# Hyena transform at half-bin frequencies: each block of 256 tokens folded into a sum and a difference of 128

### What does this kernel compute?

```python
def long_conv_bidir(u, h_fwd, h_bwd):
    """y[i] = sum_j h_fwd[j] u[i-j] + sum_{j>=1} h_bwd[j] u[i+j], via FFT of size 2L."""
    length = u.shape[1]
    kern = jnp.concatenate([h_fwd, jnp.zeros_like(h_fwd[:1]), jnp.flip(h_bwd[1:], 0)], 0)
    u_f = jnp.fft.rfft(u.astype(jnp.float32), n=2 * length, axis=1)
    k_f = jnp.fft.rfft(kern, n=2 * length, axis=0)
    return jnp.fft.irfft(u_f * k_f[None], n=2 * length, axis=1)[:, :length]

def hyena_mix(z, conv_w, conv_b, h_fwd, h_bwd, d_skip):
    z = dwconv_centred(z, conv_w, conv_b)
    x0, x1, v = jnp.split(z, 3, axis=-1)
    w = x1 * v
    return x0 * (long_conv_bidir(w, h_fwd, h_bwd).astype(w.dtype) + d_skip * w)
```

### Which lines change?

Each block of 256 values is folded: element n and element 255 - n are added and subtracted, which gives two tiles of 128. At frequencies k + 1/2 (instead of k) and with the phase taken from the block's middle, the real part of a spectrum needs one of the two tiles and the imaginary part the other. So a token block takes 4 products of `three` instead of 8, and a lag block too. The two lag blocks that belong to one output block are both multiplied by TensorE into the same PSUM bank, so that VectorE's signed add goes away, and there is no ninth filter group; there are four filter rows instead of five. GpSimd folds the filter values in the first stage and `w` in the third. VectorE subtracts the two real products in the Hyena stage, GpSimd adds once where it added and subtracted.

```diff
...
@@ -76,24 +79,14 @@
     f["deltas"] = np.abs(np.linspace(math.log(1e-2) / 0.3, math.log(1e-2) / 1.5, 512))[None]
 
 
-    n = np.arange(OWN)
-    fr = np.arange(OWN)
-    th = 2 * np.pi * np.outer(n, fr) / NPT
+    w = 2 * np.pi * (np.arange(OWN) + 0.5) / NPT
+    alternating = (-1.0) ** np.arange(OWN)
+    th = np.outer(np.arange(P) - (OWN - 1) / 2, w)
     re, im = np.cos(th), -np.sin(th)
-    nyq = (-1.0) ** n
-    i0 = im[:, :P].copy()
-    i0[:, 0] = nyq
-    a0 = re[:, :P].copy()
-    a0[:, 0] = nyq
-    b0 = im[:, :P].copy()
-    b0[:, 0] = 0
-    fwd = np.stack([re[:, :P], re[:, P:], i0, im[:, P:], a0, b0], 1)
-    f["dft"] = fwd.reshape(2, P, 6, P).transpose(1, 0, 2, 3)
-    inv = np.concatenate([2 * np.cos(th).T, -2 * np.sin(th).T], 0) / NPT
-    inv[0] = 1.0 / NPT
-    inv[OWN] = nyq / NPT
+    f["dft"] = np.stack([re, im, -alternating * im, alternating * re], 1).reshape(P, 8, P)
+    th = np.outer(w, np.arange(OWN) - (OWN - 1))
+    inv = np.concatenate([np.cos(th), -np.sin(th)], 0) * 2 / NPT
     f["idft"] = inv.reshape(4, P, OWN).transpose(1, 0, 2)
-    f["sign"] = ((-1.0) ** np.arange(P))[:, None]
     f["halo"] = np.tile([[float(core > 0), float(core < NCORES - 1)]], (P, 1))
     f["own_hot"] = np.tile(np.eye(NCORES)[core][None], (P, 1))
     f["ident"] = np.eye(P)
...
@@ -342,6 +337,15 @@
             def lag_tile(s):
 
                 return s // 2 + PAIR * (s % 2)
+
+            def block_tiles(o):
+
+                return (16, 17) if o == 2 * FOLDS else (4 * (o // 2) + o % 2, 4 * (o // 2) + o % 2 + 2)
+
+            def lag_block(o):
+                return NLAG - 1 if o == 2 * FOLDS else o // 2 + FOLDS * (o % 2)
+            HALF = {block_tiles(o)[h]: (o, h) for o in range(NLAG) for h in range(2)}
+            SECOND = [[o for o in range(NLAG) if block_tiles(o)[1] % FRING == r] for r in range(FRING)]
 
             def window(s):
                 s = s % NWIN
@@ -452,14 +456,25 @@
                 def _(pool):
                     g = nc.gpsimd
                     st = pool_steps.on(pool)
-                    for s in range(NFT):
-                        f = lag_tile(s)
-                        pool.wait_ge(filt_done, s + 1)
-                        if f % 2 == 0 and f < NFT - 2:
-                            st(g.tensor_tensor(filt[0:1, s % FRING, :], filt[0:1, s % FRING, :], skip[:, f // 2, :], ALU.add))
-                        pool.dma_start(filt_dram[f], filt[:, s % FRING, :]).then_inc(filt_out[s % FRING], 16)
-                    for s in range(FRING):
-                        pool.wait_ge(filt_out[s], 16 * len(range(s, NFT, FRING)))
+                    pool.wait_ge(hid_done, 6)
+                    for o in range(NLAG):
+                        s, z = block_tiles(o)
+                        f = lag_block(o)
+                        one, two, total = filt[:, s % FRING, :], filt[:, z % FRING, :], arg[:, o % 2 * 512:o % 2 * 512 + 512]
+                        pool.wait_ge(filt_done, z + 1)
+                        if f < NLAG - 1:
+                            st(g.tensor_tensor(one[0:1, :], one[0:1, :], skip[:, f, :], ALU.add))
+                        after(pool, sum_out[o % 2], 16 * (o // 2))
+                        g.tensor_tensor(total, one, two, ALU.add).then_inc(fold_sum, 1)
+                        pool.wait_ge(fold_sum, o + 1)
+                        pool.dma_start(filt_dram[2 * f], total).then_inc(sum_out[o % 2], 16)
+                        g.tensor_tensor(two, one, two, ALU.subtract).then_inc(fold_done, 1)
+                        pool.wait_ge(fold_done, o + 1)
+                        pool.dma_start(filt_dram[2 * f + 1], two).then_inc(filt_out[z % FRING], 16)
+                    for r in range(FRING):
+                        after(pool, filt_out[r], 16 * len(SECOND[r]))
+                    for r in range(2):
+                        pool.wait_ge(sum_out[r], 16 * len(range(r, NLAG, 2)))
 
                 @block.tensor
                 def _(pe):
...
@@ -564,7 +579,12 @@
                         dve.wait_ge(gen_mm, s + 1)
                         dve.wait_ge(win_done, s + 1)
 
-                        after(dve, filt_out[s % FRING], 16 * (s // FRING))
+                        if s >= FRING:
+                            o, h = HALF[s - FRING]
+                            if h == 0:
+                                dve.wait_ge(fold_done, o + 1)
+                            else:
+                                dve.wait_ge(filt_out[s % FRING], 16 * (SECOND[s % FRING].index(o) + 1))
                         v.tensor_tensor(filt[:, s % FRING, :], pa[:, s % 4, :], window(s), ALU.mult).then_inc(filt_done, 1)
 
                     def split(u):
...
@@ -1325,8 +1343,15 @@
                             if q == NCH:
                                 pool.wait_ge(row_in[0], 96)
 
-                            after(pool, wt_mm, 2 * (q - NCH - 1))
-                            g.tensor_tensor(wx[:, q % 2, j // 2, :], cb[:, (i - 1) % 4, :], cb[:, i % 4, :], ALU.mult).then_inc(prd_done, 1)
+                            n = q - NCH
+                            after(pool, fold_done, 2 * n)
+                            g.tensor_tensor(wx[:, 0, j // 2, :], cb[:, (i - 1) % 4, :], cb[:, i % 4, :], ALU.mult).then_inc(prd_done, 1)
+                            if j == NW - 1:
+                                pool.wait_ge(prd_done, NB * (n + 1))
+                                after(pool, wt_mm, 2 * n)
+                                first, second = wx[:, 0, :, 0:P], wx[:, 0, :, CO - 1:P - 1:-1]
+                                g.tensor_tensor(wx[:, 1, :, 0:P], first, second, ALU.add).then_inc(fold_done, 1)
+                                g.tensor_tensor(wx[:, 1, :, P:CO], first, second, ALU.subtract).then_inc(fold_done, 1)
                         elif what == "input":
                             t, i = n
                             pool.wait_ge(gate_read, 2 * SEGS * (t + 1))
@@ -1374,11 +1399,11 @@
                                 mm.then_inc(gate_mm, 1)
                         elif what == "turn":
                             q, i = divmod(n, 2)
-                            pe.wait_ge(prd_done, NB * (q + 1))
+                            pe.wait_ge(fold_done, n + 1)
 
                             after(pe, wsl_done, n)
                             for t in range(NB):
-                                mm = pe.transpose(pw[:, t * P:(t + 1) * P], wx[:, q % 2, t, i * P:(i + 1) * P], ident[:, :])
+                                mm = pe.transpose(pw[:, t * P:(t + 1) * P], wx[:, 1, t, i * P:(i + 1) * P], ident[:, :])
                             mm.then_inc(wt_mm, 1)
 
                 @block.scalar
@@ -1606,16 +1631,15 @@
 
 
         with ExitStack() as cx:
-            R0, R1, I0, I1, A0, B0 = range(6)
-            FILTER_ROWS = (R0, R1, A0, B0, I1)
-            H_A, H_A0, H_B = slice(0, 2), 2, slice(3, 5)
+            FILTER_ROWS = [((0, 0), (1, 4)), ((0, 1), (1, 5)), ((1, 2), (0, 6)), ((1, 3), (0, 7))]
+            REAL, IMAG = slice(0, 2), slice(2, 4)
             NM = len(FILTER_ROWS)
-            HR, NPR = 3, 5
+            HR, NPR, GR = 3, 4, 6
             raw = lag_tiles
-            gh = sb(cx, "gh", [P, 4, 512], F32R)
-            gl = sb(cx, "gl", [P, 4, 512], F32R)
-            tabh = sb(cx, "tabh", [P, 2 * 6 * P], F32R)
-            tabl = sb(cx, "tabl", [P, 2 * 6 * P], F32R)
+            gh = sb(cx, "gh", [P, GR, 512], F32R)
+            gl = sb(cx, "gl", [P, GR, 512], F32R)
+            tabh = sb(cx, "tabh", [P, D], F32R)
+            tabl = sb(cx, "tabl", [P, D], F32R)
             itab = tab[:, 0:4 * OWN]
             ith = sb(cx, "ith", [P, 4, OWN], F32R)
             itl = sb(cx, "itl", [P, 4, OWN], F32R)
...
@@ -1683,18 +1707,14 @@
                         g.tensor_tensor(yl[:, b, :, :], src[:, :, :], yh[:, b, :, :].bitcast(F32), ALU.subtract).then_inc(yl_done, 1)
                     for j in range(NCORES):
                         p = prods[j % 2]
-                        if j < NCORES - 1:
-                            pool.wait_ge(prod_done, NPR * j + 2)
-                            if j == 0:
-                                g.tensor_tensor(yr, p[0], p[1], ALU.subtract).then_inc(yr_done, 1)
-                            else:
-                                pool.wait_ge(yr_done, j)
-                                st(g.tensor_tensor(yr, yr, p[0], ALU.add))
-                                g.tensor_tensor(yr, yr, p[1], ALU.subtract).then_inc(yr_done, 1)
+                        if 0 < j < NCORES - 1:
+                            pool.wait_ge(minus_done, j)
+                            pool.wait_ge(yr_done, j)
+                            g.tensor_tensor(yr, yr, p[0], ALU.add).then_inc(yr_done, 1)
                         if j == NCORES - 1:
                             for e in range(0, EARLY, 2):
                                 low_branch(pool, g, e, wl_pool)
-                        pool.wait_ge(prod_done, NPR * j + 5)
```

(115 more changed lines are left out.)

### What did one profiled run look like?

The page is one execution under the profiler, slowest core; times in us unless marked ns, Lnnn a source line. Parts: engine busy times, 40 slices in busy tenths (PEclk is TensorE's granted clock), DMA queues, the critical chain, the costliest instruction groups (busy, mean ns, idle before and its releaser), DMA issues. The chain is left out here.

```text
span 1058.2 us, 16276 instructions; the slowest of 8 cores (1039.1 to 1058.2 us)
## 1 busy us (share of the span) xinstructions
PE 910.0 (86%) x5970; PEld 790.7 (75%) x5970; DVE 639.5 (60%) x1129; ACT 521.5 (49%) x1013; POOL 467.5 (44%) x329
## 2 busy tenths in 40 slices
PE   4587889799899999798998889889899679996795
PEld 1237878678788889688997889879878568775784
DVE  4745981863844434153753774946836748988586
ACT  5535854643656566233556737447366153332451
POOL 0344221240432517344442753925726225777592
PEclk9757989989999999899999999989989889998998
DMA  8946653643656535679562243322410345540571
GB/s 253 353 157 199 191 180 105 199 154 100 186 173 193 186 113 177 213 212 313 157 167 65 71 130 121 90 74 97 128 54 21 127 156 189 193 156 1 144 259 40
DMA packets 89596, 161.30 MB, mean 152 GB/s; under 512 B 9640, under 2 KB 53482, under 8 KB 88365
## 3 DMA queue, kind: packets, MB, share of 16 engines
q1 hardware_dynamic: 87790, 154.50, 46.1%
q0 software_dynamic: 1728, 5.77, 1.4%
HBM read 127.74 MB, written 32.51 MB: 151 GB/s over the span
## 5 line engine op out<-in xcount | busy, mean ns | idle before, releaser
L172 PE MATMUL pb<-uh,wh 128*128 128x260 f32 x768 | 227.5, 296 | 10.3 <-POOL ul L1320 6.8
L174 PE MATMUL pb<-uh,wl 128*128 128x260 f32 x768 | 221.5, 288 | 0.0
L173 PE MATMUL pb<-ul,wh 128*128 128x260 f32 x768 | 221.2, 288 | 0.0
L172 PE MATMUL pp<-uh,wh 128*128 128x256 f32 (+2 forms) x544 | 176.2, 324 | 14.4 <-DVE wl L953 11.1
L173 PE MATMUL pp<-ul,wh 128*128 128x256 f32 (+2 forms) x544 | 170.9, 314 | 0.0
L174 PE MATMUL pp<-uh,wl 128*128 128x256 f32 (+2 forms) x544 | 170.7, 314 | 0.0
L172 PEld LDWEIGHTS pb<-uh,wh 128*128 128x128 f32 x768 | 149.2, 194 | 15.3 <-DVE wl L1468 9.9
L173 PEld LDWEIGHTS pb<-ul,wh 128*128 128x128 f32 x768 | 150.0, 195 | 0.6 <-issue 0.2
L174 PEld LDWEIGHTS pb<-uh,wl 128*128 128x128 f32 x768 | 149.3, 194 | 0.0
L770 POOL TENSOR_TENSOR wl<-wide,wh 128x1024 fp32r<-128x1024 f32 x28 | 67.1, 2396 | 178.5 <-ACT wh L863 178.5
L1320 POOL TENSOR_TENSOR ul<-ur,uh 128x260 fp32r<-128x260 f32 x120 | 106.2, 909 | 83.9 <-ACT uh L1402 60.7
(11 more groups left out here) (276 smaller groups left out, 1958.6 us busy)
## 6 DMA issues: line engine op xcount, KB each, us to landing
wide<-in_w_in SPq DMA_DIRECT2D x58, 512.0 KB, 5.4
ur<-u_dram SPq DMA_DIRECT2D x60, 260.0 KB, 3.6
wm<-in_w_mod SPq DMA_DIRECT2D x8, 1024.0 KB, 11.0
wide<-in_x SPq DMA_DIRECT2D x16, 512.0 KB, 5.1
u_dram<-tok SPq DMA_DIRECT2D x32, 256.0 KB, 3.1
bm<-in_bias SPq DMA_DIRECT2D x8, 768.0 KB, 6.3
wide<-in_near SPq DMA_DIRECT2D x10, 512.0 KB, 7.0
wide<-in_lru_gate SPq DMA_DIRECT2D x8, 640.0 KB, 5.5
```

The costliest lines, as they stand in the source:

```text
L172: pe.matmul(bank, wh, xh, start=first, stop=False)
L173: pe.matmul(bank, wh, xl, start=False, stop=False)
L174: return pe.matmul(bank, wl, xh, start=False, stop=last)
```

### What were the times without the change?

| | before |
|---|---|
| time, median of 3 runs | 1057.67 us (1057.54 to 1059.07) |
| the profiled execution's own time | 1060.09 us |
| span of its slowest core (core 2) | 1058.2 us |
| PE, PEld busy | 910.0, 790.7 us |
| DVE, ACT, POOL busy | 639.5, 521.5, 467.5 us |
| first stage (0 to 84 us): PE, DVE, ACT, POOL busy | 48.21, 45.30, 39.32, 21.19 us |
| third stage (434 to 846 us): the same | 360.35, 244.08, 207.72, 201.44 us |
| Hyena transforms (852 to 964 us): the same | 108.57, 87.01, 36.28, 70.55 us |
| Hyena end and inverse (964 to 986 us): the same | 13.34, 17.20, 5.84, 9.28 us |

### What was expected?

TensorE was taken to bound the Hyena transforms, and VectorE after the change. 1057.7 - 32 (transforms) + 4 (first stage) + 8 (third stage) + 3 (tail) gave about 1040 us; range 1024 to 1052 us, 8 times in 10.

### Faster or slower?

Run time went up by 2.1%.

The changed kernel takes 1079.34 us (median of 4 runs, 1075.18 to 1089.79) against 1058.37 us (4 runs) for the one before: a ratio of 1.0208, 95% interval 1.0133 to 1.0283. The kernel is about 21 us slower, with 174 fewer matmuls of 512 columns.

The account below looks back on a forecast made before the run.

Parts of the forecast that it names:

- the change moves the limit of the transforms from TensorE to VectorE: Hyena transforms: TensorE would need only 8.7 us a block, 70 us in all; VectorE then sets the limit, about 9.1 us.
- The price of a low part: Hyena transforms: each of VectorE's two low parts a block takes 1.53 us, as measured while GpSimd was working.
- The 4 us for a first filter group at the low clock: Hyena transforms: 4 us for the first filter group at TensorE's low clock, on top of 76 us for the blocks.
- I take 9.5 us a block: Hyena transforms: token spectra wait until four products free their banks; 76 us, with 4 us 80 instead of 112.
- about 4 us before the stage can end: First stage: after the last window tile GpSimd still does two folds and what it is behind, about 4 us lost.
- The price of a fold: First and third stages: one fold on GpSimd takes 1.36 us.
- what it is behind: First stage: GpSimd's backlog at the last window tile, counted with two folds of 1.36 us in about 4 us.
- about 8 us: Third stage: 16 folds on GpSimd; TensorE's five waits, 16.4 us, each grow by a fold or more, with the end turns.
- The tail: Hyena tail: the low part of branch tile 1 now comes behind the last sum, about 3 us lost.
- A way to a slower kernel: VectorE and GpSimd hold one another up, 13.5 us a block; 16 turns wait 22 us; about 1083 us, slower chance 0.05.

### Why was the prediction wrong?

The prediction was 1040 us, a gain of 18 us; the kernel became 21 us slower (ratio 1.0208, 1.0133 to 1.0283). The main cause is the work that the change gives to GpSimd: its folds lengthen the first stage by 16.4 us and the third, with the stretch behind it, by 15.6 us, 32 us in all, while the Hyena transforms, where 32 us were to be won, won only 14 us because their filter tiles were loaded a block too late. By the medians of the stretches, 37 us lie between the forecast's terms and the result: 18 in the Hyena transforms, 12.4 in the first stage, 7.6 in the third and behind it, and 1.3 in stretches without a term, less 2.3 in the tail. With the filter fold alone left out the first stage took 81.7 us and not 99.9, and the kernel was 16.5 us faster. With the token fold alone left out the third stage and the stretch behind it were 14.6 us shorter. With the loads alone moved a block ahead the Hyena transforms took 84.1 us and not 98.2. With all three edits the kernel ran 42.3 us faster than the changed one, at 0.9808 of the kernel before. These differences of whole times carry 10 to 12 us either way; the stretches, read from the profiles, are what the account rests on.

**Right only for a kernel whose tiles come in time: the change moves the limit of the transforms from TensorE to VectorE.** The prediction said 9.5 us a block, set by VectorE, and 80 us in all. In the kernel as it was changed, VectorE's first products started 11.8 us apart on average (893.6 to 976.1 us). With the loads a block earlier they started 9.0 to 9.6 us apart and the stage took 84.1 us. The price of a low part was a little low: 1.53 us was taken, 1.87 us measured (14 of them), 1.63 us with the loads earlier. VectorE's pace includes waiting for GpSimd: two low parts (VectorE's subtractions with two inputs from SBUF) took 5.66 us together while GpSimd added, and four took 2.49 us while it was idle. The 4 us for a first filter group at the low clock were more than enough: the first 12 of its 24 matmuls took 5.2 us from start to start where 12 at 0.23 us take 2.8, and the kernel before pays a part of that too. The Trainium skill, GPSIMD Engine Reference, section Key points, says that GpSimd shares its SBUF interfaces with VectorE and gets in the way of VectorE's instructions with two SBUF inputs; the trace agrees. The products, which read one operand from PSUM, stayed at 1.21 us.

**The step that failed most, by 18 us: "I take 9.5 us a block" in the Hyena transforms, from busy times alone.** It reckoned what each engine does and not when its operands come. The removed ninth filter group had also been the head start of the loads. Without it, the load of the tiles that ScalarE takes after filter group j was issued only when TensorE had ended token block j (902.46 us behind 901.51 us), and ScalarE could take them 5.6 us later, at 908.06 us; ScalarE waited 55.5 us for such tiles, and with it the copies of spectra that were already there. The gain was 14 us and not 32; with the loads a block earlier it was 28. The Trainium skill, PSUM — Partial Sum Buffer, section Engine vs sequencer instructions, says that ScalarE's queue is strictly first in, first out; the trace agrees, as the four copies begin only behind the late casts (909.26 us behind 908.06 us). The code showed all of this: the order list without its first entry, the loads still at 2n+4, and ScalarE reading six ahead where it had read four.

**The step that failed in the first stage: "about 4 us before the stage can end"; it was 16.4 us.** The price of a fold was nearly right (1.36 us taken, 1.27 us measured). What was missed is the chain: on GpSimd a block is a skip row, a sum and a difference of about 1.3 us each and two stores of 0.56 us, with 0.3 us ahead of each store, 5.6 us in all, eight blocks like this and one without the skip row. VectorE had delivered the last tile at 82.0 us, GpSimd ended at 93.1 us. The prediction looked only at the work behind the last tile and put hardly more than a microsecond on "what it is behind" (two folds of 1.36 us are 2.7 of its 4). VectorE was held up as well, 9.9 us in three waits, since its tile slots came free late: in the kernel before it had ended its last tile at 75.3 us.

**The step that was mis-sized in the third stage: "about 8 us"; it was 15.6 us.** The mechanism was right: TensorE's five waits for GpSimd grew from 16.4 to 26.5 us. A fold took 1.73 to 1.78 us on average, not 1.36, and a wait grew by 2.0 us, which makes 10.1 us of the 15.6. The rest goes with a lower clock of the stage: 0.92 to 0.94 where the kernel before had 0.92 to 0.96, and PE busy for about 360 us in the median core where it had been about 355, with the same matmuls. Without the fold both went back: the clock to 0.93 to 0.96, the stage to 390.8 us. That the longer waits lower the clock isn't shown, though: with the filter fold left out and the token fold kept, six cores had only 0.87 to 0.88 in this stage (PE busy for 369 to 375 us), with waits of 22 to 23 us, and the stage took as long as ever, 405.8 us. Waits and clock can't be told apart by these runs.

**The tail: 3 us were taken, 0.7 us measured.** Little came of the low part of a branch tile that moved behind the last sum.

**The range.** The prediction gave 1024 to 1052 us, and the kernel took 1079. A way to a slower kernel was named with 1083 us and given a chance of 5%. That its number lies near the result is luck. It assumed 13.5 us a block in the Hyena stage and 22 us in the third. The Hyena transforms took 12.3 us a block (98.2 / 8), for another reason (late loads, not VectorE and GpSimd holding one another up), the third stage grew by 15.6 us and not 22, and the first stage, which that sentence left at 4 us, by 16.4.

### What carries over to other kernels?

When a change takes work from the engine that bounds one stage and gives a little to another engine elsewhere, write that engine's whole chain for one step, with the stores it issues and its waits, and compare it with the pace of what feeds it; here it took 5.6 us a block, the tiles had all been there at 75.3 us before the change and were at 82.0 us after it, and the folds ended at 93.1 us with the next stage waiting for them. When a software pipeline loses a stage or an entry at its head, look for what was running ahead thanks to it: loads placed by the old order come late in the new one, and one moved line was worth 14 us of a 98 us stage. In this kernel the gain in matmuls became a gain in time only once ScalarE, which takes its work in order, got its tiles a step ahead.

### What did the runs show of the hardware?

- On GpSimd a tensor operation on one partition of 512 values took as long as one on 128 partitions: in the first stage of the changed kernel 1.25 to 1.27 us for seven of the eight skip rows (1x512; the other 1.39) and 1.26 to 1.29 us for 16 of the 18 operations of the folds (128x512; the others 1.34 and 1.60).
- TensorE's granted clock was lower where its matmuls waited. The same 288 matmuls of the transforms had a mean granted clock of 0.87 to 0.91 in the eight cores where the stage waited for loads (98 us) and of 0.94 to 0.95 where it did not (84 us). It was 0.97 to 0.99 where they ran almost without a gap in the kernel before. The first filter matmuls, behind 9.10 us of idling, ran at the lower level, 1.2 GHz (a granted clock of 0.50 for the first four): most of the first twelve started 0.43 us apart, those behind them 0.23 us.
- A subtraction of VectorE with two inputs from SBUF (128x512) took 0.62 us while GpSimd was idle (four in 2.49 us) and 2.8 us while GpSimd added (two in 5.66 us). Its products with one operand in PSUM (128x1024) took 1.21 to 1.22 us in both cases.
- In the changed kernel's profiled execution two cores, 0 and 1, had a mean clock of 0.78 in the last stretch, where the others had 0.90 to 0.94, and their output matmuls took 432 to 437 ns, where those of core 2 took 390 to 395; their stretch was 53.8 and 53.7 us long, the others' 49.9 to 53.5. That is up to 3 us of the slowest core's time that no edit explains.
